# Attention of a hybrid layer: scores and values issued in pairs of units

**Profiler page.** How to read it: one execution, slowest core, us unless ns; L and a number is a source line. 1 busy time by engine, 2 the same in 40 slices (tenths; PEclk the granted TensorE clock), 3 DMA queues, 4 the chain that set the end, 5 groups by cost and what they waited for, 6 DMA issues and landing times.

```text
span 1635.8 us, 27755 instructions; the slowest of 8 cores (1620.2 to 1635.8 us)
## 1 busy us (share of the span) xinstructions
PE 1535.0 (94%) x10419; PEld 773.9 (47%) x10572; DVE 625.8 (38%) x859; ACT 622.3 (38%) x927; POOL 279.9 (17%) x180
## 2 busy tenths in 40 slices
PE   3999999999999999999999999988888885989999
PEld 0444444444445555555444444455555553434444
DVE  2413323414412333333540002468787875421211
ACT  2541543453231122223565312078888885300000
POOL 1012440342202323432000000011122221100000
PEclk9999999999999999999999999999999997999999
DMA  9782344234231443344367821155554448596543
GB/s 245 139 212 78 97 136 142 56 112 142 59 77 30 94 93 62 75 80 83 79 161 149 176 39 39 65 133 120 122 121 122 109 109 226 120 261 178 190 154 129
DMA packets 169377, 196.89 MB, mean 120 GB/s; under 512 B 112160, under 2 KB 132640, under 8 KB 163232
## 3 DMA queue, kind: packets, MB, share of 16 engines
q1 hardware_dynamic: 161328, 155.27, 32.5%
q0 software_dynamic: 7920, 39.85, 15.4%
HBM read 180.86 MB, written 54.07 MB: 144 GB/s over the span
## 4 chain that ended last, share of the span: by engine, by line
PE 86%; DMA 4%; ACT 4%; issue 2%; DVE 2%; SPq 2%; ACTq 0%; DVEq 0%
PE PP L604 14%; PE PP L638 13%; PE PP L445 13%; PE PP L425 13%; PE PP L1187 11%; PE PP L928 7%; PE PP L1034 4%; PE PP L686 3%; PE PP L998 3%; ACT pt L1102 3%; DMA xr<-xres 2%; PE PP L618 1%; DMA xp<-xT 1%; DMA mix<-mix_s 1%; SPq L911 1%
## 5 line engine op out<-in xcount | busy, mean ns | idle before, releaser
L425 PE MATMUL PP<-hT,wk 128*128 128x512 bf16 x1004 | 233.5, 384 | 7.8 <-DVE hT L408 6.8
L604 PE MATMUL PP<-hT,ring 128*128 128x416 bf16 x1280 | 229.1, 339 | 0.0
L1102 ACT ACTIVATE pt<-PP 128x1024 bf16<-128x1024 f32 x192 | 188.1, 1018 | 94.9 <-PE PP L998 94.6
L445 PE MATMUL PP<-wv,hT 128*128 128x512 bf16 x1003 | 222.2, 379 | 1.1
L638 PE MATMUL PP<-hT,ring 128*128 128x512 bf16 x1003 | 220.4, 379 | 1.1
L1187 PE MATMUL PP<-wo,mix 128*128 128x512 bf16 x910 | 201.8, 382 | 8.6 <-DVE ot L1197 7.6
L604 PEld LDWEIGHTS PP<-hT,ring 128*128 128x128 bf16 x1280 | 125.1, 98 | 100.9
L425 PEld LDWEIGHTS PP<-hT,wk 128*128 128x128 bf16 x1024 | 100.5, 98 | 132.4 <-issue 14.1
L1142 DVE TENSOR_TENSOR pt<-pt,masks 128x1024 bf16<-128x1024 bf16 x192 | 138.8, 738 | 55.3 <-ACT pt L1102 54.8
L445 PEld LDWEIGHTS PP<-wv,hT 128*128 128x128 bf16 x1024 | 100.3, 98 | 122.7 <-issue 3.4
L638 PEld LDWEIGHTS PP<-hT,ring 128*128 128x128 bf16 x1024 | 100.2, 98 | 120.8
(11 more groups left out here) (92 smaller groups left out, 1490.9 us busy)
## 6 DMA issues: line engine op xcount, KB each, us to landing
xp<-xT SPq DMA_DIRECT2D x28, 1024.0 KB, 13.0
ring<-wsm POOLq DMA_DIRECT2D x40, 512.0 KB, 8.0
xr<-xres SPq DMA_DIRECT2D x64, 256.0 KB, 3.4
out<-ot SPq DMA_DIRECT2D x64, 256.0 KB, 2.1
kT_s<-kTo SPq DMA_DIRECT2D x16, 512.0 KB, 2.9
v_s<-vst SPq DMA_DIRECT2D x32, 256.0 KB, 4.0
kT<-kT_s SPq DMA_DIRECT2D x8, 1024.0 KB, 8.9
vcl<-v_s SPq DMA_DIRECT2D x32, 256.0 KB, 4.4
```

The lines of the kernel that those rows point to most:

```text
L425: m = e.matmul(bank(KB[hp % 4]), lhsT=wk[hp][:, c, :], rhs=hT[:, c, (k % 4) * 512:(k % 4) * 512 + 512], start=(c == 0), stop=(c == 15))
L445: m = e.matmul(bank(6 + cb), lhsT=hT[:, c, t0:t0 + 128], rhs=wv[cb][:, c, :], start=(c == 0), stop=(c == 15))
L604: m = e.matmul(bank(b + n % 2)[:, 0:CH], lhsT=w[:, ck, :], rhs=hT[:, ck, CH * k:CH * k + CH], start=(ck == 0), stop=(ck == 15))
L1102: e.activation(out=pt[n % 3][:], in_=PP[n % 2][:], func=AF.Exp, scale=0.125).then_inc(*T.up("exp", n))
```

**Timings so far.**

| | before |
|---|---|
| time, median of 2 runs | 1635.3 us (1633.39 to 1637.22) |
| the profiled execution | 1637.39 us, span of the slowest core 1635.8 us |
| TensorE busy (matmuls) | 1535.0 us, 94% of the span |
| ScalarE busy | 622.3 us, 38% |
| VectorE busy | 625.8 us, 38% |
| exponentials of the scores (L1102) | 192 of 1018 ns, 188.1 us |
| masks (L1142) | 192 of 738 ns, 138.8 us |
| attention stage | about 1078 to 1403 us of the span |

**Computes.**

```python
h = rms_norm(x); z = h @ w_in            # [conv parts | q | k | v | attn gate]
q = rms_norm(q per head); k = rms_norm(k per head)      # 16 heads of 64
for (window, dilation) in ((128, 1), (512, 4), (2048, 16)):
    # every query: itself and the keys at distances d, 2d, ..., window behind
    scores = q @ k.T * 64 ** -0.5        # masked to the band
    p = exp(scores - max); l = sum(p); o = p @ v / l
o = sum of the three o, weighted by their shares of the denominators
y_b = o * silu(gate)
y = x + concat(y_a, y_b) @ w_out
```

**Modification.** TensorE issues the scores of two units, then half a query projection where one is due, then the values of the two units before these. There are four tiles of probabilities where there were three. VectorE copies or adds a closed group's banks one unit later. The steps of a query's norm are spread otherwise: square and logarithm together, two units behind the projection's step on ScalarE; exponential and product two units later. The divisions (`INV`) move by one or two units. In the start (`act_conv`) the norm's two ScalarE steps are only split into two functions.

```diff
-    pt = [sb(f"pt{i}", [128, 1024], BF16) for i in range(3)]
+    pt = [sb(f"pt{i}", [128, 1024], BF16) for i in range(4)]
...
-    def act_qrs(e, j):
+    def act_qlg(e, j):
         e.wait_ge(*T.at("qnorm", j))
         if j >= 2:
             e.wait_ge(*T.at("qb", j - 2))
         e.activation(out=qln[j % 2][:], in_=bank(7 - j % 2), func=AF.Ln, bias=RMS_EPS, scale=1.0 / 64).then_inc(*T.up("qlg", j))
+
+    def act_qrs(e, j):
         e.wait_ge(*T.at("qlg", j))
...
-    INV = {24 * hp + ((18, 21, 27, 31) if hp < 7 else (15, 19, 23, 26))[g]: (hp, g) for hp in range(8) for g in range(4)}
+    INV = {24 * hp + ((20, 22, 28, 32) if hp < 7 else (16, 20, 24, 26))[g]: (hp, g) for hp in range(8) for g in range(4)}
...
     def pe_attn(e):
-        for it in range(NIT + 2):
+        for it in range(0, NIT + 2, 2):
             if it < NIT:
                 pe_scores(e, it)
+                pe_scores(e, it + 1)
             if GAP[it]:
                 j, k = GAP[it]
                 pe_q(e, j, 8 * k, 8 * k + 8)
...
             if it >= 2:
                 pe_values(e, it - 2)
-            if it and GAP[it - 1] and GAP[it - 1][1]:
-                pe_qn(e, GAP[it - 1][0])
+                pe_values(e, it - 1)
+            if GAP[it] and GAP[it][1]:
+                pe_qn(e, GAP[it][0])
 
     def act_attn(e):
...
-                if n >= 3:
-                    e.wait_ge(*T.at("O", n - 3))
+                if n >= 4:
+                    e.wait_ge(*T.at("O", n - 4))
...
-                e.activation(out=pt[n % 3][:], in_=PP[n % 2][:], func=AF.Exp, scale=0.125).then_inc(*T.up("exp", n))
+                e.activation(out=pt[n % 4][:], in_=PP[n % 2][:], func=AF.Exp, scale=0.125).then_inc(*T.up("exp", n))
             if it >= 2 and GAP[it - 2] and GAP[it - 2][1]:
-                act_qrs(e, GAP[it - 2][0])
+                act_q(e, GAP[it - 2][0])
+                act_qlg(e, GAP[it - 2][0])
+            if it >= 4 and GAP[it - 4] and GAP[it - 4][1]:
+                act_qrs(e, GAP[it - 4][0])
...
-            if it >= 1 and GAP[it - 1] and GAP[it - 1][1]:
-                act_q(e, GAP[it - 1][0])
...
     def dve_attn(e):
...
-            n = it - 2
+            n = it - 3
             if 0 <= n < NIT and closes(n):
...
-            if it >= 2 and GAP[it - 2] and GAP[it - 2][1]:
-                dve_q(e, GAP[it - 2][0])
+            if it >= 4 and GAP[it - 4] and GAP[it - 4][1]:
+                dve_q(e, GAP[it - 4][0])
```

More of the change, by code:

```diff
@@ L719, in act_conv @@
             act_q(e, j)
+            act_qlg(e, j)
             act_qrs(e, j)
@@ L1034, in pe_values @@
                     m = e.matmul(cols(bank(b)[64 * h:64 * h + 64], a, n), lhsT=v[:, 64 * h:64 * h + 64] if b == 4 else st,
-                                 rhs=pt[it % 3][:, 512 * h + p0:512 * h + p0 + n], start=(first and k == 0), stop=True,
+                                 rhs=pt[it % 4][:, 512 * h + p0:512 * h + p0 + n], start=(first and k == 0), stop=True,
                                  skip_group_check=True)
@@ L1140, in dve_attn @@
                 m2 = masks[:, kind, :].unsqueeze(1).to_broadcast([128, 2, 512])
-                pv = pt[n % 3][:].rearrange("p (t c) -> p t c", t=2)
+                pv = pt[n % 4][:].rearrange("p (t c) -> p t c", t=2)
                 e.tensor_tensor(out=pv, in0=pv, in1=m2, op=ALU.mult).then_inc(*T.up("mask", n))
-            n = it - 2
+            n = it - 3
             if 0 <= n < NIT and closes(n):
```

**Estimate beforehand.** It took an interplay of TensorE, ScalarE and VectorE, not one engine, to hold the attention stage. Sum: 1635 - 13 (fewer changes) - 6 (logarithm waits) + 2 (mask waits) = 1618 us, range 1599 to 1643 us.

**After the run.** New time over old: 0.9939, so faster.

| | before | after |
|---|---|---|
| time, median (of 10 and 11 runs) | 1637.8 us | 1627.6 us |
| ratio, 95% interval | | 0.9939 (0.9927 to 0.9951) |
| profiled execution, span of its slowest core | 1635.8 us | 1625.4 us |
| first to last score of the first pattern, mean of 8 cores | 301.7 us | 290.3 us |

What follows compares the result with a forecast made beforehand.

Steps and rivals of the forecast that it cites:

- Half of the changes between scores and values go: Attention stage, first seven head pairs: 96 score-to-value changes instead of 192; 84 at 0.16 us TensorE idling save 13 us.
- those 30 us: First seven head pairs: about 10% is TensorE idle time, some 30 us, the most a new order can win there.
- Projections wait 6 us less for the logarithm, values 2 us more for masks: Attention stage: of 8.2 us projection waits for logarithms, 6 won; values' 6.2 us mask waits unchanged or 2 us lost.
- ScalarE is near its limit, and this stops the gain from growing: Attention stage: 192 exponentials of 1018 ns take 195 us, so ScalarE nears its limit once TensorE is quicker.
- The last head pair wins nothing: Last head pair: TensorE, busy 18.9 of 33 us, waits 12.8 us for transfers into mix; quicker order only waits longer.
- The way to a loss: Query norm, 27 groups: ScalarE idles 0.9 us between square and logarithm, adding 24 us, less 13 us: 1646 us.

**Why the prediction was right in its direction and range, and too high in its gain.**

The main cause of the measured gain is TensorE's own time, the time in which it waits for no other engine. In the first seven head pairs and the start of the eighth (the stretch), on core 0, it took 302.7 us before and 289.1 us after, while the waits in it stayed, 30.8 us before and 30.6 us after. TensorE's busy time per matmul fell from 69.6 to 65.8 ns. It falls because going from values to scores, and so from one division of the array to another, costs about 0.10 us (0.16 us between starts where 0.05 us is usual), and the pairs halve the number of such steps. This gain needs the rest of the change, the query norm's new place above all: with pairs alone, the norm, the copies and the divisions left where they were, the kernel took 1649.8 us, ratio 1.0092, and ScalarE stood idle for 44.9 us ahead of the norm's squares.

- *Half of the changes between scores and values go, 84 in the first seven head pairs at 0.16 us each, 13 us.* Right as a cause and near in size: 13.4 us of TensorE's own time went on core 0, 11.3 us in the mean of six cores. That the sum came so near is partly luck, as price and count were both read wrong. The 0.16 us is the idle time ahead of a weight load, not of a matmul. The timeline shows about 0.10 us more between two matmuls, and 84 changes in each of two directions are saved, 17 us by that price, more than was measured. The prediction also took these changes for idle time of TensorE, of which it counted some 30 us in all. The profile has them within busy time: idle time per matmul did not fall (6.2 ns before, 6.6 ns after), so those 30 us were no bound on this gain. A kernel without pairs, with values three units behind their scores and all else as changed, bears out that the changes cost: TensorE's own time is 268.0 us there on core 0, 9.5 us above the changed kernel's 258.5. The Trainium skill, "TensorEngine Tiling (Array Packing)", section "Key Properties", says that changing the tiling mode, and not just the tile, drains TensorE. The trace agrees that such a change costs time, about 0.10 us.
- *Projections wait 6 us less for the logarithm, values 2 us more for masks.* This is the step that failed: the sum took the waits to fall by 4 us net, and they fell by 0.2 on core 0 and not at all in the mean of six cores. The first of the two was 4.6 us (8.8 to 4.2). The second had the wrong sign: 4.5 us of waits for masks on core 0 went to none, since a second unit of scores, and often half a projection, now stands ahead of the values. What the sum left out ate both: scores wait 16.9 us for exponentials where they waited 10.1, the norm's matmul waits 2.7 us for the square, and the waits for `tot` and `acc` changed by less than 1 us together.
- *ScalarE is near its limit, and this stops the gain from growing.* Right as a mechanism, and without a number in the sum, where it belonged with about 7 us. It isn't a limit over the whole stage but one that takes turns. In a pair of units with half a projection ScalarE waits for TensorE; in a pair without one TensorE waits for ScalarE. The timeline of after on core 0 shows both. Behind a pair with half a projection the exponentials start 1.17 us late, for want of scores; behind the next pair, which has none, the second scores start 0.50 us late, for want of an exponential:

```profile
1128.02 3.77 ACT L1107 ACTIVATE pt<-PP 128x1024 bf16<-128x1024 f32 x4 [1.17 <-PE PP L1001]
...
1130.10 0.42 PE L1001 MATMUL PP<-qb,kT 64*128 64x128 bf16 x8 [0.50 <-ACT pt L1107]
1130.45 1.90 PE L929 MATMUL PP<-hT,ring 128*128 128x512 bf16 x8
```

  Spreading the projection over more pairs of units cut the waits for exponentials from 17.3 to 7.2 us on core 1, and yet the ratio was 0.9948 against 0.9939: waits for squares, copies and logarithms took their place. So the remaining waits can't be won one at a time.
- *The last head pair wins nothing.* Right: TensorE waits 12.8 us for the transfers into `mix` before and after on the slowest core, and what follows the stretch takes 0.6 us longer.
- *The way to a loss: 0.9 us of idling of ScalarE ahead of each logarithm, 24 us.* The idling came (27 waits, 21.2 us in all), the loss did not. With the logarithm put one exponential later in half of the cases the idling fell to 11.0 us, and the kernel was not faster than the changed one but slower, ratio 0.9968 against 0.9939: the scores then waited 21.9 us for exponentials where they waited 16.9.

In sum 17 us were forecast and 10.0 us came. In the mean of the 8 cores the stretch fell by 11.4 us: the changes gave some 11 us where 13 were forecast, the waits nothing where 4 us were counted. On core 0 it fell by 13.6 us. The granted clock sets the cores apart in part (over the stretch 0.98 before and 0.99 after on core 0, 1.00 and 0.99 on core 5, which gained 10.7 us); how much of the difference it makes stays open. The range of 1599 to 1643 us holds the time before as well, so that the time fell inside it says little of the mechanism.

The new order is also not the only way to this time. Without pairs, but with values three units behind their scores and the norm spread in the same way, the ratio was 0.9952. There the changes are all paid for, and the waits on core 0 fall from 30.8 to 23.1 us. And the copies' new place is worth nothing that can be measured: with it undone the ratio was 0.9939 too. The fourth tile of probabilities and the new place of the divisions were not undone by themselves in any run.

**What to carry to other kernels.**

Where several engines hold each other within some per cent of their limits, split a stage's time into the engine's own time and its waits, and forecast them apart; a gain in its own time comes through only if the waits stay, and new waits for the next engine have to be in the sum with a number. An order that groups work of one kind on one engine has to be matched on the others: nothing that waits for a long piece of work may stand between the members of a group, or the group costs more than it saves. An idle time of a second engine costs nothing while the first has nothing ready for it; before moving work into it, look at what it would then stand in front of.

**What the runs showed of the hardware.**

With pairs alone the granted clock fell in the middle of the attention stage, where it had been 1.00. The window of that kernel, core 0 (columns as in the windows above):

```profile
1100.00:1300.00 200.00, 173.90 (x2466) 102.42 (x2463) 150.54 (x219) 153.88 (x202) 39.90 (x41) 0.97 0.49 111
```

```profile
L928 PE MATMUL PP<-hT,ring 128*128 128x512 bf16 x432 | 103.7, 383 | 8.8 <-ACT qln L950 8.8
```

```profile
L929 PE MATMUL PP<-hT,ring 128*128 128x512 bf16 x431 | 109.8, 401 | 1.2
```

They alone took 6.1 us more, in size half of the 12.0 us by which the stretch grew on this core (302.7 to 314.7 us). In five-microsecond windows of that kernel one fall is seen to follow on idle time of TensorE, which was busy 3.88 and then 3.17 of 5 us:

```profile
1220.00:1225.00 5.00, 3.88 (x56) 2.45 (x58) 4.62 (x7) 4.37 (x6) 1.44 (x1) 1.00 0.32 85
1225.00:1230.00 5.00, 3.17 (x62) 2.00 (x57) 4.29 (x7) 4.00 (x5) 1.69 (x2) 0.92 0.42 111
1230.00:1235.00 5.00, 5.00 (x62) 2.69 (x62) 1.45 (x3) 2.43 (x4) 0.00 (x0) 0.74 0.69 108
```

The Trainium skill, "TensorE: Matmul & The Clock Gate", Part 1, section "What's actually happening", names 1.2 and 2.4 GHz as the two levels of this clock and says that activity releases the throttle. The windows fit that, with a fall to 0.74 behind less activity. The changed kernel without its pairs, in which TensorE waited 88.2 us in the stretch, had a clock of 0.93 there. So in a stage this tight, a wait that is added can cost a second time through the clock; no run varied the waits alone to show how much.
